# Attention: VectorE scales a unit's probabilities ahead of the next unit's bias and peaks

### Which function is being tuned?

```python
# sliding window, with a sink per head
s = einsum('bnqkgd,bnjkd->bnkgqj', q, kb) * SWA_SCALE + bias
m = maximum(max(s, -1), sink)
p = exp(s - m)
p = p / (sum(p, -1) + exp(sink - m))
y_a = einsum('bnkgqj,bnjkd->bnqkgd', p, vb)
# latent attention
s = (einsum('bqhr,bkr->bhqk', q_lat, ckv) + einsum('bqhe,bke->bhqk', q_rope, krope)) * MLA_SCALE
o_lat = einsum('bhqk,bkr->bqhr', softmax(s), ckv)
# gate, whose products fill TensorE between the attention's steps
g = sigmoid(x @ w_gate + b_gate)
```

### Which lines change?

In each step of VectorE's loop over the units, `normalise(u + 1)` moves from behind `peaks(u + 2)` and `turned_half(u)` to the front of the step. The instructions are the same. The other engines' programs are untouched.

```diff
@@ -1336,12 +1336,13 @@
                 peaks(1)
                 normalise(0)
                 for u in range(NU):
+
+                    if u + 1 < NU:
+                        normalise(u + 1)
                     if u + 2 < NU:
                         peaks(u + 2)
                     if u >= NAP:
                         turned_half(u)
-                    if u + 1 < NU:
-                        normalise(u + 1)
 
 
                     if u == 1:
```

### What did one profiled run look like?

One profiled execution on the slowest core, in us unless ns is written; L12 is line 12 of the kernel. 1 busy time (PEld: TensorE's weight loads), 2 busy tenths in 40 slices (PEclk: granted clock), 3 DMA queues, 4 the chain that ended last, 5 costly groups with the idle time before them and its releaser, 6 DMA issues. The chain is left out here.

```text
span 1877.9 us, 31836 instructions
## 1 busy us (share of the span) xinstructions
PE 1841.2 (98%) x12458; PEld 1749.6 (93%) x12458; DVE 1011.4 (54%) x1581; ACT 655.0 (35%) x1381; POOL 540.4 (29%) x244
## 2 busy tenths in 40 slices
PE   8999999999999999999999999999999999999996
PEld 8988887999999999999998888889999999999996
DVE  3576544459754333443766865435696443244447
ACT  4245443343433212332332544434333331132323
POOL 2331111133143244333422322112323333433331
PEclk9999999999999999999999999999999999999998
DMA  7362422322121122211252623224211211222121
GB/s 226 102 163 69 129 82 91 130 103 68 68 90 61 68 73 90 88 52 57 89 137 67 162 65 126 92 68 146 104 68 70 88 56 68 80 88 83 48 71 60
DMA packets 67002, 171.19 MB, mean 91 GB/s; under 512 B 16376, under 2 KB 33456, under 8 KB 59056
## 3 DMA queue, kind: packets, MB, share of 16 engines
q1 hardware_dynamic: 66896, 169.72, 27.8%
HBM read 152.47 MB, written 19.61 MB: 92 GB/s over the span
## 5 line engine op out<-in xcount | busy, mean ns | idle before, releaser
L722 POOL TENSOR_TENSOR w_lo<-w_raw,w_hi 128x1024 fp32r<-128x1024 f32 (+2 forms) x230 | 530.1, 2313 | 1264.9 <-ACT w_hi L809 1245.8
L809 ACT ACTIVATE w_hi<-w_raw 128x1024 fp32r<-128x1024 f32 (+2 forms) x228 | 218.1, 974 | 438.0 <-PE ps L1704 435.1
L1704 PE MATMUL ps<-x_hi,w_hi 128*128 128x320 f32 x1408 | 321.5, 309 | 0.0
L1704 PE MATMUL ps<-x_lo,w_hi 128*128 128x320 f32 x1408 | 320.8, 309 | 0.0
L1704 PE MATMUL ps<-x_hi,w_lo 128*128 128x320 f32 x1408 | 320.7, 309 | 0.0
L1704 PEld LDWEIGHTS ps<-x_hi,w_hi 128*128 128x128 f32 x1408 | 235.4, 188 | 0.3
L1704 PEld LDWEIGHTS ps<-x_lo,w_hi 128*128 128x128 f32 x1408 | 235.4, 188 | 0.0
L1704 PEld LDWEIGHTS ps<-x_hi,w_lo 128*128 128x128 f32 x1408 | 235.4, 188 | 0.0
L1604 DVE TENSOR_SCALAR f_conv<-f_ext,vec 128x656 f32<-128x656 f32 x44 | 63.9, 1453 | 202.9 <-ACT tail L1045 200.5
L1971 PE MATMUL ps<-x_hi,w_hi 128*128 128x320 f32 x512 | 163.5, 319 | 1.2 <-ACT logits L899 1.2
L1971 PE MATMUL ps<-x_hi,w_lo 128*128 128x320 f32 x512 | 158.3, 309 | 0.0
(11 more groups left out here) (304 smaller groups left out, 3183.7 us busy)
## 6 DMA issues: line engine op xcount, KB each, us to landing
w_raw<-in_slabs SPq DMA_DIRECT2D x84, 1024.0 KB, 4.8
w_raw<-in_slabs SPq DMA_DIRECT2D x20, 768.0 KB, 4.1
gate_logits<-logits SPq DMA_DIRECT2D x64, 160.0 KB, 2.1
gates<-gate_logits SPq DMA_DIRECT2D x16, 640.0 KB, 6.8
w_raw<-in_slabs SPq DMA_DIRECT2D x16, 640.0 KB, 3.7
ckvc<-in_ckvc SPq DMA_DIRECT2D x16, 256.0 KB, 2.7
ckvc_t<-in_ckvc_t SPq DMA_DIRECT2D x16, 256.0 KB, 3.0
w_raw<-in_slabs SPq DMA_DIRECT2D x6, 512.0 KB, 5.8
```

The lines of the kernel that those rows point to most:

```text
L722: pool.tensor_tensor(to, w_raw[:, s % 2, c], hi.bitcast(F32), ALU.subtract).then_inc(wlo_ready, 1)
L809: A(w_hi[:, s % 2, c], w_raw[:, s % 2, c], ACT.Copy).then_inc(whi_ready, 1)
L1704: ins = MM(out_[:, a, :], w, x[:, t, a * HT:(a + 1) * HT], start=t == 0 and w is wh and x is hi, stop=t == tiles - 1 and w is wl)
```

### What were the times without the change?

| what | value |
|---|---|
| time, median of 3 | 1879.79 us (1879.74 to 1879.81) |
| profiled execution | 1880.07 us, span 1877.9 us |
| granted TensorE clock, mean | 0.996 |
| TensorE busy | 1841.2 us (98%) |
| VectorE busy | 1011.4 us (54%) |
| ScalarE busy | 655.0 us (35%) |
| GpSimd busy | 540.4 us (29%) |

### Did it help?

About level: a run takes 0.34% more time than it did.

The kernel takes 1886.56 us (median, 1885.26 to 1887.78) against 1879.8 us before: the ratio is 1.0034, with a 95% interval of 1.0025 to 1.0042. It is 6.8 us slower.

What follows compares the result with a forecast made beforehand. TensorE, busy 98% of the span, was taken to bound the kernel. Prompt gates 3.2 us later, less what four waits give back (at most 2.25 us), net +0.95 us a layer and a little more, +2.5 us in all: 1882.3 us, range 1878 to 1887.

Steps and rivals of the forecast that it cites:

- the main mechanism: In prompt units, bias and peaks, exponentials and scaling stand in a row; late exponentials delay the gate logits' copy and gate product.
- the chain takes 6.4 us a unit: Full prompt unit: bias and peaks 2.9 us, exponentials 2.0 us, scaling about 1.5 us, against 6.6 us of TensorE between gates.
- The 3.3 us set against it: TensorE's time for a prompt unit without a gate product, about 3.3 us, so that such a unit leaves the chain behind.
- TensorE would come to the last prompt gate 3.2 us later: Last prompt gate of each layer about 3.2 us later, with the 1.35 us saved on scaled probabilities already counted.
- the other four waits for scaled probabilities: TensorE's waits in each layer besides the prompt unit's 1.35 us; they give back at most 2.25 us a layer.
- The slower way out: Serial chain stretches by another microsecond in each layer's prompt units and the small waits stay: about 1886 us.

### Why was the prediction partly right?

The forecast was 1882.3 us, within 1878 to 1887, and slightly slower; it gave more chance to a time within 0.2% (0.49) than to a slower one (0.38). The time measured is 1886.56 us, slower by 0.34%. The direction and the main mechanism were right, and the size was not: 2.5 us was forecast and 6.8 us came, so that the time lies near the upper end of the range and not in the class held most likely.

**The main cause.** In the window attention's prompt units the new order puts bias and peaks, exponentials and scaling in one serial chain, about 6.4 us a unit. TensorE needs 6.6 us for a unit with a gate product (148.46 to 155.08) and 3.1 us for the one without (145.36 to 148.46). So the chain falls behind TensorE at the unit that has no gate product, and it reaches TensorE through ScalarE's copy of the gate logits, which is programmed behind the exponentials of the unit two ahead. TensorE waits 3.14 us a layer for that copy, where before it waited 1.35 us for scaled probabilities. With the new order in these units alone the kernel took 1888.5 us; with the new order everywhere but there it took 1879.55 us. With the changed order kept in all units and the logits of units 4 and 5 copied ahead of the exponentials it took 1880.32 us. So the late copy carries the loss.

**That the chain takes 6.4 us a unit** held: in the trace after, the exponentials of units 4, 5 and 6 end at 145.97, 152.40 and 158.84, 6.43 and 6.44 us apart. The 3.3 us set against it for TensorE's unit without a gate product stood in no row of the prediction; the unit takes 3.1 us.

**That TensorE would come to the last prompt gate 3.2 us later** held in kind: the transposes before it start at 166.03 and not at 162.24, 3.8 us later. What the sum lacked is the clock, and that the size came so near is in part luck, as the waits alone gave less than 3.2 us. TensorE's granted clock was at 1.00 through this stretch before; after the 3.14 us wait it is at 0.50, the lower of its two levels, 1.2 GHz and not 2.4. The gate product behind that wait starts 2.2 us later than before (159.31 against 157.09), and the slow matmuls of this product bring the other 1.6 us. By the granted clock in windows of 2.5 us this slows the matmuls by 1.65 to 1.7 us a layer, 3.3 us in all. With the wait filled by matmuls whose results nobody reads, the clock stayed at 1.00 there, and the stretch from TensorE's first wait for gate logits to the sample units was 1.05 us shorter in each layer. So about that much of the 3.8 us is the clock's own; by this estimate the lag without the fall would have been about 2.7 us. The Trainium skill, in "TensorE: Matmul & The Clock Gate", section "What's actually happening", gives TensorE two rates, 1.2 GHz in its idle state and 2.4 GHz in its busy one; the 0.50 behind the wait and the 1.00 from 165 us on agree with it.

**That the other four waits for scaled probabilities, in the sample and latent units, would give back up to 2.25 us a layer** is the step that failed most. The forecast has them give back about 1.95 us a layer, from 3.2 us later to 1.25 us. By TensorE's last wait of the attention (it ends at 343.73 before and 347.15 after) the 3.8 us had only come down to 3.4 us. The four waits did go, from 2.28 us (0.92 + 0.46 + 0.34 + 0.56) to 0.20 us, but two others came: 0.67 and 1.12 us for VectorE's copy of the transposed probabilities, 1.99 us together with the 0.20 us left. So VectorE's scaling came earlier, but what VectorE does behind it came later. Here is how the longer one arises, in the timeline after the change:

```profile
247.95 2.35 POOL L722 TENSOR_TENSOR w_lo<-w_raw,w_hi 128x1024 fp32r<-128x1024 f32 x1 [9.81 <-ACT w_hi L809]
248.04 2.55 DVE L1303 TENSOR_SCALAR probs<-probs,st_ri 128x528 f32<-128x528 f32 x1
...
251.30 0.42 DVE L1310 COPY probs_t<-ps 128x256 f32<-128x256 f32 x1
...
251.88 0.74 PE L1906 MATMUL ps<-ident,probs 128*128 128x128 f32 x5 [1.12 <-DVE probs_t L1310]
```

The scaling of unit 24, a sample unit of the latent attention, runs into GpSimd's subtraction for the weights (247.95 to 250.30) and takes 2.55 us. Before, GpSimd's subtraction had ended at 247.43 when the scaling started, and the scaling took 0.49 us:

```profile
245.08 2.35 POOL L722 TENSOR_TENSOR w_lo<-w_raw,w_hi 128x1024 fp32r<-128x1024 f32 x1 [9.93 <-ACT w_hi L809]
...
247.89 0.49 DVE L1303 TENSOR_SCALAR probs<-probs,st_ri 128x528 f32<-128x528 f32 x1
```

The peaks and the copy behind it are late by about as much, and TensorE waits 1.12 us for that copy ahead of the transposes of unit 24, where it had waited 0.56 us for the scaling. Over the first layer's attention the 80 scalings took 40.5 us after the change and 27.5 us before, and in both traces those of over 2 us run beside such a subtraction and end within 0.3 us of its end. No run moved GpSimd's work by itself, so this is read from the traces and not shown by an experiment. The Trainium skill, in "GPSIMD Engine Reference", section "1. Specifications", has GpSimd sharing its SBUF interfaces with VectorE, in contention with VectorE's instructions that are in a 2-port perf mode or have two SBUF inputs; the 2.55 us beside the 0.49 us agree with that. With the new order in the sample and latent units alone the kernel took 1879.55 us, 0.9997 of the time before (0.9988 to 1.0007): the two effects cancel, and moving the scaling there is worth nothing that can be measured.

**The sum as it came out**, for one layer: TensorE's waits for gate logits, scaled probabilities and the copy `probs_t` in the attention 4.25 us before and 5.86 us after, so 1.6 us more; the lower clock 1.7 us; together 3.3 us. The lag at the end of the attention is 3.4 us in the first layer; in the second it grows from 3.0 us at the first wait for gate logits (1061.85 against 1058.84) to 6.4 us at the last wait of the attention (1275.44 against 1269.02), as about 0.4 us was regained in between. That makes the 6.5 us by which the span grew.

**The slower way out** that the prediction named, a chain longer by 1 us in each layer with the small waits staying, was put at about 1886 us. Its terms add up to more: 2 x (3.2 + 1.0) = 8.4 us, or 1888.2 us. The small waits did stay (2.28 us a layer before, 1.99 us after), but the chain did not stretch. So it is luck that 1886 us lies close to the 1886.56 us measured.

### What carries over to other kernels?

Putting a step ahead of another on one engine also makes everything behind it wait for what that step waits for: add up the loop that closes (here peaks, exponentials, scaling, peaks) and set it beside the other engine's period, in the stage where the units are heaviest. Then look at what stands behind the late step in the third engine's program, since the wait may come out there: a copy that frees a single bank belongs ahead of work that can be late. When TensorE gets a wait of 3 us that it did not have, price the matmuls behind it at the lower clock as well: behind both waits of 3.1 us here the clock fell, and that cost 1.65 to 1.7 us each.

### What did the runs show of the hardware that was not expected?

- The clock can also fall behind short waits. In the kernel whose wait was filled with matmuls it was at 0.50 from 192.5 to 195 us, behind a wait of 0.67 us that ended at 191.80. The changed kernel has the same wait of 0.67 us, to 192.34, and stayed at 1.00, as did the kernel before behind its 1.35 us, to 149.62. With the new order in the window attention's prompt units alone it fell behind 0.34 us, to 0.50 from 212.5 to 215 us. Which waits bring it down was not settled.
- In the changed kernel a VectorE scaling of 128x144 took 2.30 us at 172.42 while GpSimd worked from 172.28 to 174.63; at 185.65 the same form took 0.29 us, although GpSimd began at 185.74, just behind its start.
- The changed kernel's eight runs spread over 2.5 us (1885.26 to 1887.78) and their mean granted clock from 0.994 to 0.996, the slowest at 0.994 and the fastest at 0.996.
